# Gates of a recurrent turn one cache page later: two pages ahead of the first gate, two instead of three in the first block

### What is the reference?

```python
y = conv(xl)                                  # width 4
r = sigmoid(einsum(xb, w_a) + b_a)            # first gate
i = sigmoid(einsum(xb, w_x) + b_x)            # second gate
log_a = -LRU_C * r * softplus(-lam)
b = sqrt(-expm1(2 * log_a)) * i * xc
h = scan(a1 * a2, a2 * b1 + b2)
lru = h * gelu(gl)
# sample attention, page by page
zp = einsum('bqhd,bkhd->bhqk', q, kp) * SCALE + bias
o_acc = o_acc + einsum('bhqk,bkhd->bqhd', wp, vp)
```

### What was edited?

Points 0 and 1 now run ahead of the first gate, point 2 stands between the gates and point 3 behind the second; the first block of the turn holds points 4 and 5 (ahead of its rows 4 and 6) instead of 3, 4 and 5. The other blocks keep three points each. ScalarE takes the two gates at points 2 and 3 instead of 1 and 2, and VectorE begins the recurrence at point 4 instead of 3. The last turn's gates are unchanged. Every matmul, transfer and activation stays; only their order changes.

```diff
                 def between(kk):
-                    if kk in (2, 4, 6) and points:
-                        point(i, points[kk // 2 - 1])
+                    if kk in (6, 4, 2)[:len(points)]:
+                        point(i, points[len(points) - 1 - (6, 4, 2).index(kk)])
...
                 gate(i, 0, "r_mm")
-                point(i + 1, 1)
+                point(*((i + 1, 2) if i + 1 < NL else (NL, 0)))
                 pe.wait_ge(sem("r_taken"), i + 1)
                 gate(i, 1, "i_mm")
...
             for i in range(1, NL):
                 point(i, 0)
+                point(i, 1)
                 gates(i - 1)
-                point(i, 2)
+                point(i, 3)
                 pe.wait_ge(sem("i_taken"), i)
-                lru_block(i, 0, (3, 4, 5))
+                lru_block(i, 0, (4, 5))
...
-                    if p in (1, 2):
-                        take_gate(i - 1, p - 1)
+                    if p in (2, 3):
+                        take_gate(i - 1, p - 2)
...
-                    if p == 3:
+                    if p == 4:
                         recurrence_a(i)
```

### What did one profiled run look like?

One profiled execution on the slowest core, in us unless ns is written; L12 is line 12 of the kernel. 1 busy time (PEld: TensorE's weight loads), 2 busy tenths in 40 slices (PEclk: granted clock), 3 DMA queues, 4 the chain that ended last, 5 costly groups with the idle time before them and its releaser, 6 DMA issues.

```text
span 3041.6 us, 60815 instructions
## 1 busy us (share of the span) xinstructions
PE 2904.2 (95%) x24110; PEld 2738.3 (90%) x24110; DVE 1740.9 (57%) x2712; ACT 1198.3 (39%) x1457; POOL 294.1 (10%) x545
## 2 busy tenths in 40 slices
PE   6799999989999899869999999999999999999999
PEld 2499999868887799869999999999999999999999
DVE  0422333344444422498888888888888655454553
ACT  1444444444445311254444444444444322222222
POOL 0000000012221100011111111111111000000000
PEclk8899999999999999989999999999999999999999
DMA  9965555456767677423333333333333633333323
GB/s 341 329 179 155 154 158 148 140 159 191 231 198 219 187 224 220 136 71 107 113 108 105 113 96 112 108 112 108 97 114 104 199 104 106 101 106 99 104 83 106
DMA packets 608846, 444.60 MB, mean 146 GB/s; under 512 B 14553, under 2 KB 556111, under 8 KB 607453
## 3 DMA queue, kind: packets, MB, share of 16 engines
q1 hardware_dynamic: 584630, 353.39, 39.6%
q0 software_dynamic: 23904, 84.15, 8.7%
q10 hardware_dynamic: 144, 4.72, 0.4%
HBM read 408.14 MB, written 34.06 MB: 145 GB/s over the span
## 4 chain that ended last, share of the span: by engine, by line
PE 85%; DVE 6%; ACT 4%; DMA 3%; issue 2%; SPq 0%; POOL 0%; DVEq 0%; ACTq 0%; POOLq 0%
PE ps L705 40%; PE ps L1082 34%; PE ps L718 2%; DMA wide<-in_w_ada_dram 2%; PE ps L892 1%; PE ps L907 1%; PE ps L779 1%; ACT w_hi L1183 1%; PE ps L797 1%; PE ps L726 1%; PE ps L751 1%; PE ps L940 1%; PE ps L828 1%; PE ps L896 1%; DVE w_lo L1636 1%
## 5 line engine op out<-in xcount | busy, mean ns | idle before, releaser
L1082 PE MATMUL ps<-ops,w_hi 128*128 128x288 f32 x4608 | 919.7, 296 | 1.5 <-DVE w_lo L2002 1.5
L1082 PEld LDWEIGHTS ps<-ops,w_hi 128*128 128x128 f32 x4608 | 740.8, 189 | 1.7 <-DVE w_lo L2002 1.7
L1636 DVE TENSOR_TENSOR w_lo<-raw,w_hi 128x1024 fp32r<-128x1024 f32 x240 | 293.9, 1225 | 691.2 <-ACT w_hi L1183 690.1
L1082 PE MATMUL ps<-ops,w_lo 128*128 128x288 f32 x2304 | 678.6, 295 | 0.0
L705 PE MATMUL ps<-gs,w_hi 128*128 128x288 f32 x3072 | 538.2, 298 | 11.7 <-DVE X L2253 11.7
L1183 ACT ACTIVATE w_hi<-raw 128x1024 fp32r<-128x1024 f32 x240 | 253.6, 1057 | 743.6 <-PE ps L705 712.4
L705 PEld LDWEIGHTS ps<-gs,w_hi 128*128 128x128 f32 x3072 | 456.4, 190 | 12.4 <-issue 6.8
L1082 PEld LDWEIGHTS ps<-ops,w_lo 128*128 128x128 f32 x2304 | 436.9, 190 | 0.0
L705 PE MATMUL ps<-act_hi,w_hi 128*128 128x288 f32 x1792 | 406.4, 309 | 22.2 <-DVE act_lo L1697 13.5
L705 PE MATMUL ps<-act_hi,w_lo 128*128 128x288 f32 x1792 | 386.9, 298 | 0.0
L705 PE MATMUL ps<-act_lo,w_hi 128*128 128x288 f32 x1792 | 386.3, 297 | 0.0
(11 more groups left out here) (341 smaller groups left out, 3156.6 us busy)
## 6 DMA issues: line engine op xcount, KB each, us to landing
raw<-in_w_up_dram SPq DMA_DIRECT2D x120, 512.0 KB, 4.4
raw<-in_w_down_dram SPq DMA_DIRECT2D x128, 384.0 KB, 3.3
raw<-in_w_in_dram SPq DMA_DIRECT2D x80, 512.0 KB, 4.7
ada_q<-in_w_ada_dram SPq DMA_DIRECT2D x80, 512.0 KB, 5.5
wide<-in_w_ada_dram SPq DMA_DIRECT2D x32, 1024.0 KB, 9.9
page<-in_cache_k_dram POOLq DMA_DIRECT2D x64, 512.0 KB, 4.6
page<-in_cache_v_dram POOLq DMA_DIRECT2D x64, 512.0 KB, 4.6
ada_o<-in_w_ada_dram SPq DMA_DIRECT2D x48, 512.0 KB, 6.5
```

Source lines behind the costliest of these rows:

```text
L1082: mm = pe.matmul(ps[:, bank, 0:HALF], w[slot][:, kk, :], moving(i, kk, low), start=i not in ADDED and kk == 0 and w is w_hi and not low, s ...
L1636: dve.tensor_tensor(w_lo[s][:], raw[s][:], w_hi[s][:].bitcast(F32), ALU.subtract).then_inc(lo_done, 1)
```

### How fast was the old version?

| what | before |
|---|---|
| time, median of 3 runs | 3039.2 us (3038.89 to 3039.59) |
| the profiled execution's own time | 3043.51 us |
| its span | 3041.6 us |
| TensorE busy | 2904.2 us (95%) |
| VectorE, ScalarE busy | 1740.9 us (57%), 1198.3 us (39%) |
| granted TensorE clock, mean | 0.977 of full speed |
| gate matmuls (L876) | 669.3 to about 1027 us |
| a value page on TensorE | 0.64 us |
| a key page on TensorE: score, two transpositions | 0.64 + 0.66 + 0.60 us |

### Did it help?

Change in run time: -0.33%.

| | before | after |
|---|---|---|
| time, median | 3039.39 us (3038.87 to 3042.39, 6 runs) | 3030.34 us (3026.76 to 3032.54, 6 runs) |
| ratio | | 0.9967, 95% interval 0.9954 to 0.9980 |
| profiled execution's own time, its span | 3043.51 us, 3041.6 us | 3032.54 us, 3030.6 us |
| granted clock, mean | 0.977 | 0.976 |

The kernel became 0.33% faster, 9 us by the medians and 10 us by the ratio. The median of 3030.3 us is just inside the range that was given, at its fast end; the ratio, put on the 3039.2 us of before, gives 3029.2 us, just outside it. The likeliest case named there was "within 0.2%"; 0.33% is beyond it, and the slow end of the interval, 0.9980, stands right at it.

What follows compares the result with a forecast made beforehand. TensorE, busy 95% of the span, was taken as the bound. Gains of 1.6 + 1.6 + 3.2 + 1.0 - 0.5 = 6.9 us, less about 1.2 us, gave 5.7 us: 3033.5 us predicted, range 3030.0 to 3038.2.

Steps and rivals of the forecast that it cites:

- within 0.2%: Whole kernel: the time changes by no more than 0.2% either way; chance 0.50, against 0.43 faster and 0.07 slower.
- The mechanism that was named for the gates: First gate: a page ahead covers ScalarE's gelu, copy and table load, point 2 fills the gap; the gelu's 1.6 us vanishes.
- The first turn was put at 1.0 us: First turn, 5.4 us of waits behind ScalarE's softplus: point 2's key copy stands behind it too, so about 1 us gained.
- The 1.2 us taken off: Later in the turn: waits that come back where TensorE waits for VectorE's key copies, about 1.2 us off the gain.
- About 2 us were expected to stay: First gate, five later turns: of 5.2 us waits about 2 us stay, as turns 3, 5, 7 have a short value page.
- 0.5 us to be added behind the second: Behind the second gate, turns 2 and 7: short waits of 0.3 us may arise, 0.5 us more.
- The way to the other side: Four pages in a row empty the page buffers and VectorE's later recurrence delays key copies: about 3046 us; slower, chance 0.07.

### Why was the prediction wrong, and what the gain is made of?

The change made the kernel faster by 9 to 10 us of 3039 us (ratio 0.9967, 0.9954 to 0.9980). The main cause is that TensorE waits less in the seven changed turns, above all at the gates: its waits fell by 7.4 us (6.2 to 3.6 us in the first turn, 14.0 to 9.2 us in the others). The stretch of these turns, from the copy of the first scores to the last gate, became 12.1 us shorter in the profiles (356.9 to 344.8 us). The forecast was 5.7 us, with "within 0.2%" as the likeliest case.

The mechanism that was named for the gates held; what failed are three terms of the sum. The first turn was put at 1.0 us and gave 2.4 to 3.8 us. The 1.2 us taken off for waits at VectorE's key copies should have been 1.4 us added. And two effects stood at nothing: a fall of the clock in turn 5 (1.6 us) and the number of breaks in the products (1.3 us).

- **The mechanism at the first gate was right.** The prediction said that a page ahead of the gate hides gelu, weight copy and table load, and a page between the gates hides the sigmoid. The wait for that sigmoid fell from 12.4 to 1.3 us, and that for the gelu (1.6 us) went to nothing.
- **Turn 1 was mis-sized: 1.0 us forecast, 3.8 us measured**, and 3.5 us with the new order in this turn alone. The prediction said that the wait only moves, as the key copy stands behind the same softplus. It overlooked what came first behind it: a copy of 0.58 us now, a table load and a sigmoid of 2.02 us before. The turn's waits fell by 2.5 us, from 6.2 to 3.6 us. The rest is a clock that was less long at its lower level (mean 0.91 before, 0.95 after), which the sum did not hold at all, and most of that is chance: in two of four profiles the old turn 1 had 0.95 as well and took 35.4 us instead of 36.4 us. At the same clock the new turn is 2.4 to 2.8 us shorter.
- **The deduction of 1.2 us had the wrong sign.** It was made for waits that come back later at VectorE's key copies. In turns 2 to 7 these fell from 5.0 to 3.6 us: turns 4 and 6 each lost most of a wait of 0.87 us. In the kernel before, VectorE's recurrence stood ahead of a key copy that TensorE needed. Beginning the recurrence a point later, with all else as before, made each of the two turns 1.07 us shorter; undoing that step in the changed kernel cost nothing, since the moved page does the same.
- **A lower clock in turn 5 was not seen: 1.6 us.** Before, behind a wait of 1.86 us at the second gate, the granted clock was 0.54 of full speed for 3.2 us, and the turn took 51.5 us; with the same gate order and no fall it took 49.9 us. At full speed the same 64 matmuls took 1.96 us, here 3.34 us. After the change the turn has neither that wait nor the fall. The Trainium skill's page TensorE: Matmul & The Clock Gate, in its Part 1, describes two levels of the clock, 1.2 and 2.4 GHz, and says that "the default state is throttled, and activity releases the throttle". The trace agrees as far as it goes: the clock was lower behind the wait and at 1.00 again from 885.4 us on, with TensorE at work all the while. But two other profiles have the same wait of 1.86 us at the same matmul and no fall. Both lack a wait of 0.87 us in the turn before; whether that is the reason stays open.
- **Waits that the change makes were half seen.** About 2 us were expected to stay at the first gate of the last five turns, and 0.5 us to be added behind the second. 1.3 us stayed. The waits behind the second gate came as foreseen, 0.26 us each in turns 2 and 7, but turns 3 and 7 had the same before, so they added nothing. In turns 3, 5 and 7 the page now ahead of the gate follows at once on the transposed weights, and waits 1.0 us for ScalarE to copy them: 3.0 us in all, and 0.8 us more for a copy of VectorE in turn 5. The prediction did not look at what point 0 holds in those turns. This error hid part of the others.
- **Fewer breaks in the products: 1.3 us, not counted.** With the third page put back into the first block, the turns 2 to 7 were longer by 1.3 us beyond the waits. The same run showed what the page behind the second gate is worth: without it TensorE waited 0.83 us for the second sigmoid in every turn, and 6.7 us of the 12.1 us were gone.
- **The way to the other side did not happen.** A ring of four page buffers that runs dry would show as waits of TensorE for key pages. In the turns there were none, before or after; the only ones (1.5 and 0.9 us) lie ahead of them.

The sum for turns 2 to 7: 293.3 us before, 285.0 us after, 8.3 us less; 4.8 us are waits (14.0 to 9.2 us), 1.6 us the clock in turn 5, 1.3 us the breaks; some 0.5 us is not assigned. The 12.1 us of the profiles are more than the 9 to 10 us of the times. About 1 us of them is the chance in turn 1; and the fall of the clock in turn 5 was seen in two profiles, so how often it comes in the timed runs is not known. The profiled spans differ by 11.0 us: the stretch began 2.0 us earlier by chance and the rest took 3.1 us longer. Of that, 2.4 us arose between the last gate and the end of the output projection's modulation rows, a stretch that took 256.8 to 259.6 us over eight profiles and 257.2 us, as before, in a kernel with TensorE's whole new order; so they are chance and no repayment.

### What carries over to other kernels?

When TensorE waits for an engine that works through a list, the length of the wait is not the only question: look at what that engine does first once it is free, and put the shortest thing that lets TensorE go on (here a copy of 0.58 us) ahead of the longest (a table load and a sigmoid of 2.02 us). Count both ends of a pair of dependent matmuls: with a filler ahead of the first gate and between the two but none behind the second, more than half of the gain was lost (6.7 of 12.1 us). Before a filler is moved, read what stands ahead of it in its new place, because a page that follows at once on another can wait for the copy of its results (1.0 us, three times here).

### What did the runs show of the hardware?

- A wait of the same length (1.86 us) at the same matmul was followed by a fall of the granted clock in two profiles and by none in two others. The fall cost 1.6 us, nearly as much as the wait. The price of this wait was its length, or almost twice that.
- ScalarE began a table load ahead of the end of what its next instruction waits for: after the change the load of 1.28 us started at 725.51 us, while the gate's matmuls had begun at 724.85 us with 1.24 us to go, and the sigmoid started at 726.80 us, directly behind the load. The Trainium skill's page ScalarE: Activation LUTs, section What ACT_TABLE_LOAD costs, gives about 1.28 us for the load and about 1.38 us more for a drain. The load agrees. The drain does not show here: the load began 0.02 us behind the weight copy before it (724.44 us, 1.05 us long) and the sigmoid 0.01 us behind the load, and the measurement decides.
- Turns 2 to 7 repeated within 0.03 us over eight profiles when their order was the same and the clock did not fall, while whole executions of one kernel differed by up to 13 us. A change of 1 us that whole times can't show is plain in such a stretch.
